# Padding the small matmuls and transposes of a streaming encoder step past 64 rows and columns

## The chip, the cores and the metric

One Trainium2 chip, and of it one core. The metric is the device time of one execution in microseconds. A core has five engines that run their own instruction streams and meet at semaphores: TensorE (PE in the profile, its weight loads PEld), VectorE (DVE), ScalarE (ACT), GpSimd (POOL) and SyncE (SP), which here issues the weight transfers.

## What is computed

One inference step of a one-layer encoder, for 16 meta tokens and 256 prompt frames (272 rows) and for 32 new frames of a running stream that has 128 cached frames. Together the kernel carries NT = 304 token columns (16 + 256 + 32); the 288 without the meta tokens are the queries (NQ), and the 304 with the 128 cached ones behind them are the keys (NKV = 432).

```python
h = rmsnorm(x);  p = h @ w_in                       # 4096 -> all branch inputs
q = rmsnorm(cq) @ w_q_up ; kv = ckv @ w_kv_up       # 16 heads: 128 + 64 rotary, 128 values
s = (q_nope.k_nope + q_pe.k_pe) * scale
s = where(chunk_of_query >= chunk_of_key, s, -inf)  # chunks of 64 frames, meta tokens first
attn = softmax(s) @ v
# mLSTM, 4 heads of 256 x 512: the chunkwise form of a gated recurrence; gives h and the states C, n, m
y = x + concat(attn * silu(z_A), mlstm * silu(z_B)) @ w_out
```

A prompt query sees the keys of its own chunk and of earlier ones, so in each block of 128 queries the first 64 must not see the last 64 keys. A new frame sees the meta tokens, the cache and the new frames, and not the prompt.

## The kernel before

**The big products.** All weights are float32. Each weight unit of 128 x 512 is fetched by SP (two units in one transfer), split by ACT into a high part (`whi`, L474) and by DVE into the rest (`wlo`, L844), and multiplied three times by `mm3` (L1278, L1281, L1282): high by high, high by rest, rest by high. One unit feeds 12 matmuls of 288 or 304 columns. ACT and DVE run three units ahead of PE (`AHEAD`), in the order of the units.

**The small products ride on hooks.** PE's program is a row of unit loops (`group`, `q_units`, `kv_units`), and after unit k the loop calls `hooks(k)`. Everything that is not a big product stands in such a hook, between two units, and PE runs it in program order:

- x tiles (`x_tile`, L1297 to L1305): before and during the first group, 32 times, the normalised rows are transposed in three pieces of 128, 128 and 48 rows (`TOK`).
- attention (`scores` L1482, `transposes` L1509, `weighted` L1522): for each of 16 heads. Eight pairs of heads are worked through in steps of 16 units, while the next pair's projections are made; within a step the scores of the two heads come after units 5 and 8, the transposes of the probabilities after 9 and 12, the weighted values after 11 and 13.
- mLSTM (`mlstm` L1582): for each of 4 heads, after units 1, 3, 6, 12, 22, 25 and 28 of the group that loads the next query and key columns.
- one-off pieces: the rotary key rows (L1448, L1468), the gate rows (L1568) and their columns (L1574, L1578).

These matmuls are on float32 operands, and each is issued as two PE instructions with a weight load of its own (x2 in the views); a transpose is one. The left number of a form such as `16*128 16x32` is the rows (contraction) and columns of the stationary operand, the right one the moving operand.

**The attention of one head.** For each of two query blocks of 128, `scores` adds three products: the non-rotary part (`qn`, L1494), the barred chunk (L1496: a row of ones for the first 64 queries by a row of -1e30, into the last 64 keys), and the rotary part (`qp` by `kpe2`, L1497). `kpe2[h]` holds the 64 rotary rows of the keys in head h's half of the partitions and zeros in the other half. The 32 new frames come as two pieces of 16 and 176 keys (L1503, L1505, L1506) with a stationary operand of 32 columns. DVE takes the row maxima (L1001), ACT the exponentials (L638), POOL multiplies by the inverse sums (L1815 to L1819), PE transposes the probabilities in eight pieces (L1514 to L1520), ACT and DVE copy them to `probT` (L646, L1016, L1017), and `weighted` (L1535) goes query block by query block over the key tiles:

```python
for cols, parts in (
        (slice(0, 128), ((0, P, 0), (1, TAIL, 416))),
        (slice(128, 256), ((0, P, 128), (1, P, 256), (2, TAIL, 544))),
        (slice(256, 288), ((0, TAIL, 672), (2, 48, 704), (3, P, 384)))):
    ... mm(bank[5][:, cols], vt[0:k, t, vh], probT[0:k, at:at + w], start=n == 0, ...)
```

`TAIL` is 16, so four of the eight matmuls contract over 16 or 48 rows only.

**The start.** ACT issues the loads of x (L459 to L464): the last 48 rows first (16 of the prompt, 32 of the new frames), then 16 meta and 112 prompt rows, then 128 prompt rows in two halves of 2048 columns. SP issues the first weight transfer when the last of them has landed (L367). ACT squares and sums the rows (L485 to L497), DVE scales them (L857), and PE's first x tile waits for that.

Of the kernel before, what the change touches and what calls it, by code (L numbers as in the profile page):

```python
# [7 lines left out]
D_MODEL = 4096  # L8
# [30 lines left out]
TAIL = C_SAMPLE - 256  # L39

# [60 lines left out]
def use(phase, bank, nth=0, i=0):  # L101
# [7 lines left out]
               ("cos", NT), ("sin", NT), ("causal_ind", 128), ("causal_neg", 64),  # L109
# [12 lines left out]
def shape_constants():  # L122
# [20 lines left out]
    part("causal_ind")[0, 0:CHUNK] = 1.0  # L143
    part("causal_neg")[0, :] = NEG
# [9 lines left out]
    return t, mask  # L154


def hymba_step(nc, x_prompt, x_sample, cache_ckv, cache_kpe, state_C, state_n, state_m, meta, norm_gain,
               w_in, b_ig, b_fg, q_a, w_qu, q_nope, q_rope, kv_a, k_rope, w_kvu, k_nope, ml_out, w_out,
               consts, mlmask,
# [6 lines left out]
    with ctx:  # L166
# [18 lines left out]
        def c(name, rows=P):  # L185
# [3 lines left out]
        ident, blockones, ones, rot, dup = c("ident"), c("blockones"), c("ones"), c("rot"), c("dup", 64)  # L189
# [23 lines left out]
        kpe2 = [sb2(f"kpe{h}", [P, NKV]) for h in range(2)]  # L213
        qn = sb2("qn", [P, 2, NQ])
        qp = sb2("qp", [P, NQ])
        kn = sb2("kn", [P, 2, NKV])
# [11 lines left out]
        prob = keep(pa)("prob", [P, 608])  # L228
        probT = keep(pa)("probT", [P, 736])
# [24 lines left out]
        Pt = sb3("Pt", [P, 512])  # L254
        Mb = sb3("Mb", [P, NT + 1])
        Mh = sb3("Mh", [ML_HEADS, NT + 1])
        rows = {n: sb3(n, [ML_HEADS, NT + 1]) for n in ("ig", "xf", "lf", "bsum", "crow", "Mrow", "mrow")}
# [6 lines left out]
        qw = sb3("qw", [P, 2, 48])  # L264
# [12 lines left out]
        mkT = keep(pm)("mkT", [P, 2, NT])  # L277
# [40 lines left out]
        kp_st, kp_zero, kp_rows, ck_out, ck_tail_out, kp_out = (sem(n) for n in (  # L318
            "kpe_stored", "kpe_zeroed", "kpe_rows", "ckv_out", "ckv_tail_out", "kpe_out"))
# [4 lines left out]
        v_ev = sem("v_evict")  # L324
        mx, ex, pn, pt_d = (sem(n) for n in ("neg_max", "exp_done", "probs_normed", "probT_minor"))
        mask_in, gb_in = sem("mask_in"), sem("gate_bias_in")
# [130 lines left out]
        def _(act):  # L457
            nc.scalar.preload_act_table_set("natural_log_exp_and_others")
            act.dma_start(xt[2][0:TAIL, :], x_prompt[0, 240:256, :]).then_inc(xrow_in[2], 16)  # L459
            act.dma_start(xt[2][TAIL:48, :], x_sample[0, :, :]).then_inc(xrow_in[2], 16)  # L460
            act.dma_start(xt[0][0:N_META, :], meta).then_inc(xrow_in[0], 16)
            act.dma_start(xt[0][N_META:P, :], x_prompt[0, 0:P - N_META, :]).then_inc(xrow_in[0], 16)
            for half, t in enumerate((1, 3)):
                act.dma_start(xt[1][:, XH[half]], x_prompt[0, 112:240, XH[half]]).then_inc(xrow_in[t], 16)  # L464
# [15 lines left out]
            for done, t in enumerate(X_ORDER):  # L480
                n = TOK[t][1]
                if t == 1:
                    act.wait_ge(xrow_in[1], 16)
                    act.wait_ge(xsq, 2)
                    nc.scalar.activation(junk[:, 0:D_MODEL // 2], xt[1][:, XH[0]], ACT.Square,  # L485
                                         accum_out=xss[:, 3:4]).then_inc(xsq, 1)
                    act.wait_ge(xrow_in[3], 16)
                    act.wait_ge(xsq, 3)
                    nc.scalar.activation(junk[:, 0:D_MODEL // 2], xt[1][:, XH[1]], ACT.Square,
                                         accum_out=xss[:, 1:2]).then_inc(xsq, 1)  # L490
# [100 lines left out]
            def v_evict(phase, i, n):  # L591

                for half, b in ((0, 1), (1, 2)):
                    act.wait_ge(full[b], use(phase, b, 1, i) + 1)
                    if half == 0:
                        nc.scalar.copy(vt[:, 0:2, :], bank[b][:, :].rearrange("p (a c) -> p a c", a=2))\  # L596
                          .then_inc(free[b], 1)
                    else:
                        nc.scalar.copy(vt[0:48, 2, :], bank[b][0:48, 0:256]).then_inc(v_ev, 1)
                        nc.scalar.copy(vt[:, 3, :], bank[b][:, 256:512]).then_inc(free[b], 1)  # L600
# [20 lines left out]
            def k_rstd(phase, i, j):  # L621
                for t in range(2):
                    b = 6 + t

                    if t == 0:
                        act.wait_ge(q_fin, 2 * j + 2)
                        act.wait_ge(qp_fin, j + 1)
                    rstd(rs2[:, t, :], bank[b][:, 0:NKV], 1.0 / NOPE, b, use(phase, b, 0, i), k_rs)

            def exps(phase, i, j, h):  # L630
# [4 lines left out]
                for t, (a, w, rows_) in enumerate(((0, 144, P), (144, 272, P), (416, 192, DEC))):  # L635
                    act.wait_ge(mx, 3 * hh + (2, 2, 3)[t])
                    src = bank[4][:, a:a + w] if t < 2 else bank[5][0:DEC, 0:w]
                    ins = nc.scalar.activation(prob[0:rows_, a:a + w], src, ACT.Exp, bias=nmax[0:rows_, t:t + 1],  # L638
                                               accum_out=psum_[0:rows_, t:t + 1])
                    ins.then_inc(ex, 1)  # L640

            def pt_main(phase, i, j, h):
# [3 lines left out]
                nc.scalar.copy(probT[:, 0:416], bank[6][:, 0:416]).then_inc(free[6], 1)  # L646
# [25 lines left out]

            with act.Fori(0, 6) as j:
# [23 lines left out]
            def row_hooks(k):  # L697
                if k == 4:

                    act.wait_ge(free[5], use("rows", 5) + 1)  # L700
                    R = rows
# [134 lines left out]
        def _(dve):  # L836
# [10 lines left out]
            for done, t in enumerate(X_ORDER):  # L847
                n = TOK[t][1]
                if done == 2:
# [3 lines left out]
                    ts_(xbias[:, :], xss[:, 3:4], 1.0 / D_MODEL, EPS, ALU.mult, ALU.add).then_inc(xbias_d, 1)  # L853
# [35 lines left out]
            nc.vector.memset(kpe2[0][64:P, :], 0.0).then_inc(kp_zero, 1)  # L889
            nc.vector.memset(kpe2[1][0:64, :], 0.0).then_inc(kp_zero, 1)  # L890
# [25 lines left out]
            def latent_norm(k):  # L916
# [5 lines left out]
                if k == 6:  # L922
# [4 lines left out]
                    dve.wait_ge(full[7], use("latent", 7) + 1)  # L927
                    nc.vector.tensor_copy(kpe2[0][0:64, NT:NKV], bank[7][0:64, 0:PAST]).then_inc(kp_st, 1)
# [5 lines left out]
            def latent(k):  # L934
# [12 lines left out]
                if k == 9:  # L947
                    dve.wait_ge(kp_n, 1)
                    dve.wait_ge(kp_zero, 2)
                    nc.vector.tensor_copy(kpe2[0][0:64, 0:NT], kpe_n[0:64, :]).then_inc(kp_st, 1)  # L950
                    nc.vector.tensor_copy(kpe2[1][64:P, 0:NT], kpe_n[64:P, :]).then_inc(kp_st, 1)
                if k == 11:
# [23 lines left out]
            def k_evict(phase, i, n, t):  # L976
                b = (3, 0)[t]
                dve.wait_ge(full[b], use(phase, b, (0, 1)[t], i) + 1)
                nc.vector.tensor_copy(kn[:, t, :], bank[b][:, 0:NKV]).then_inc(free[b], 1)
# [93 lines left out]
            def row_hooks(k):  # L1073
                if k == 3:
# [5 lines left out]
                    nc.vector.memset(R["crow"][:, :], 0.0).then_inc(r_v, 1)  # L1080
# [18 lines left out]
                if k == 7:  # L1099
# [6 lines left out]
                    nc.vector.memset(qw[:, :, :], 0.0).then_inc(qw_z, 1)  # L1106
                if k == 13:
# [8 lines left out]
            def mlstm(phase, i, h):  # L1116
                first = isinstance(h, int) and h == 0

                def hooks(k):
                    if k == 0:  # L1120
                        dve.wait_ge(free[6], use("rows", 6) + 1)
                        ts_(Mh[:, :], R["Mrow"][:, :], ident[0:ML_HEADS, ds(h, 1)], None, ALU.mult).then_inc(mh_d, 1)
# [49 lines left out]
                    if k == 19:  # L1172
# [3 lines left out]
                        for t, (_, n) in enumerate(MQT):  # L1176
# [96 lines left out]
        def _(pe):  # L1273
# [24 lines left out]
            def x_tile(k):  # L1298
                b = 4 + k % 4
                fill("x", b, k // 4)  # L1300
                for t, (c0, n) in enumerate(TOK):
# [142 lines left out]
            def latent(k):  # L1444
                if k == 1:
                    pe.wait_ge(free[0], use("narrow", 0) + 1)
                    fill("latent", 6)
                    mm(bank[6][:, 0:NT], dup, nraw[0:64, :], start=True, stop=True).then_inc(full[6], 1)  # L1448
# [15 lines left out]
                if k == 10:  # L1464
                    pe.wait_ge(kp_n, 1)
                    fill("latent", 7, 2)
                    for t, (c0, n) in enumerate(TOK):
                        ins = tr(bank[7][0:n, 64 * t:64 * t + 64], kpe_n[0:64, c0:c0 + n], ident[0:64, 0:64])  # L1468
# [13 lines left out]
            def scores(phase, i, j, h):  # L1482

                if h == 0:
                    pe.wait_ge(q_fin, 2 * j + 2)
                    pe.wait_ge(qp_fin, j + 1)
                    pe.wait_ge(kp_st, 3)
                    pe.wait_ge(free[7], use("latent", 7) + 1)
                pe.wait_ge(k_fin, 2 * j + h + 1)
                fill(phase, 4, h, i)  # L1490
                ind, neg = c("causal_ind"), c("causal_neg")
# [3 lines left out]

# [453 lines left out]
```

## Time and profile before

| | us |
|---|---|
| device time, median of 3 runs | 2207.32 (2206.52 to 2209.59) |
| span of the profiled execution, first to last instruction | 2203.5 |
| PE busy in it | 2158.0 (98%) |
| DVE, ACT, POOL busy | 1036.5, 897.3, 200.1 |
| DMA moved | 321.02 MB, mean 146 GB/s |
| granted TensorE clock | 0.996 |

The page shows no time of its own for the profiled execution beside its span. In the chain of waits a row is start, duration, and what the time went to: for PE the duration runs to the start of the next piece of PE's work, so the rows of a stretch add up to it. In the timeline a row is one instruction or a run of equal ones, with start and duration, and in brackets the idle time of that engine before it. A matmul's own duration there includes the way through the array and overlaps its neighbours.

### The profile page before, as it was taken

How to read it: one execution, taken by the hardware profiler on the slowest of the kernel's cores; microseconds unless marked ns; L12 is line 12 of the kernel's file. 1: busy time of each engine (PE TensorE's matmuls, PEld its weight loads, DVE VectorE, ACT ScalarE, POOL GpSimd, SP SyncE). 2: the span in 40 equal slices, each digit the busy share in tenths (PEclk: the TensorE clock that was granted, in tenths of full speed). 3: DMA queues.
4: the chain of work that ended last, by engine and by line, in shares of the span. 5: the costliest groups of instructions: out<-in, count | busy, mean ns of one | idle time of the engine just before them, and what ended most of it. 6: DMA issues, size and time to landing. Idle time of an engine off the chain costs nothing.

```text
span 2203.5 us, 41629 instructions
## 1 busy us (share of the span) xinstructions
PE 2158.0 (98%) x15350; PEld 2050.7 (93%) x15350; DVE 1036.5 (47%) x1851; ACT 897.3 (41%) x1759; POOL 200.1 (9%) x268
## 2 busy tenths in 40 slices
PE   4999999999999999999999999999999999999997
PEld 4999988888899889798897999999999999999997
DVE  4544554454444444344443544444444554444443
ACT  4443454444443333333343444444444553333332
POOL 1000122223210000000000100000000000000000
PEclk9999999999999999999999999999999999999999
DMA  6455442222235454454543655555555555555553
GB/s 191 138 165 156 116 124 79 74 89 82 88 113 163 123 150 139 123 156 115 152 144 111 174 166 164 168 162 163 167 165 162 166 179 181 181 181 182 183 176 116
DMA packets 189821, 321.02 MB, mean 146 GB/s; under 512 B 20408, under 2 KB 65552, under 8 KB 189296
## 3 DMA queue, kind: packets, MB, share of 16 engines
q1 hardware_dynamic: 182464, 296.92, 46.1%
q0 software_dynamic: 5360, 15.19, 2.0%
q10 hardware_dynamic: 1904, 7.60, 1.2%
q8 instruction: 67, 1.10, 0.2%
q14 instruction: 26, 0.21, 0.0%
HBM read 310.04 MB, written 9.62 MB: 145 GB/s over the span
## 4 chain that ended last, share of the span: by engine, by line
PE 97%; DMA 1%; ACT 0%; DVE 0%; issue 0%; POOL 0%; ACTq 0%; DVEq 0%; POOLq 0%; SPq 0%
PE bank L1278 28%; PE bank L1281 27%; PE bank L1282 27%; PE bank L1535 2%; PE bank L1674 1%; PE bank L1638 1%; DMA xt<-in_x_prompt_dram 1%; PE bank L1423 1%; PE bank L1424 1%; PE bank L1421 1%; PE bank L1497 1%; PE bank L1304 1%; PE bank L1438 1%; PE bank L1480 1%; PE bank L1494 1%; PE bank L1725 0%
## 5 line engine op out<-in xcount | busy, mean ns | idle before, releaser
L844 DVE TENSOR_TENSOR wlo<-raw,whi 128x512 fp32r<-128x512 f32 (+1 forms) x1256 | 815.3, 658 | 1033.7 <-ACT whi L474 1031.0
L474 ACT CAST whi<-raw 128x512 fp32r<-128x512 f32 (+1 forms) x1256 | 713.8, 577 | 1124.2 <-PE bank L1282 1070.2
L1278 PE MATMUL bank<-xhi,whi 128*128 128x288 f32 (+2 forms) x3104 | 936.7, 302 | 3.0 <-issue 2.3
L1282 PE MATMUL bank<-xhi,wlo 128*128 128x288 f32 (+2 forms) x3104 | 925.8, 298 | 0.0
L1281 PE MATMUL bank<-xlo,whi 128*128 128x288 f32 (+2 forms) x3104 | 924.6, 298 | 0.0
L1278 PEld LDWEIGHTS bank<-xhi,whi 128*128 128x128 f32 (+1 forms) x3104 | 585.1, 189 | 12.0 <-issue 7.0
L1281 PEld LDWEIGHTS bank<-xlo,whi 128*128 128x128 f32 (+1 forms) x3104 | 585.3, 189 | 0.9 <-issue 0.2
L1282 PEld LDWEIGHTS bank<-xhi,wlo 128*128 128x128 f32 (+1 forms) x3104 | 584.2, 188 | 0.0
L1278 PE MATMUL bank<-mhi,whi 128*128 128x288 f32 x1024 | 303.9, 297 | 0.0
L1281 PE MATMUL bank<-mlo,whi 128*128 128x288 f32 x1024 | 302.5, 295 | 0.0
L1282 PE MATMUL bank<-mhi,wlo 128*128 128x288 f32 x1024 | 302.5, 295 | 0.0
L1278 PEld LDWEIGHTS bank<-mhi,whi 128*128 128x128 f32 x1024 | 193.2, 189 | 0.5
L1281 PEld LDWEIGHTS bank<-mlo,whi 128*128 128x128 f32 x1024 | 193.1, 189 | 0.0
L1282 PEld LDWEIGHTS bank<-mhi,wlo 128*128 128x128 f32 x1024 | 192.7, 188 | 0.0
L1278 PE MATMUL bank<-cqhi,whi 128*128 128x288 f32 x288 | 91.2, 317 | 1.4 <-ACT vt L596 0.7
L1282 PE MATMUL bank<-cqhi,wlo 128*128 128x288 f32 x288 | 85.0, 295 | 0.0
L1281 PE MATMUL bank<-cqlo,whi 128*128 128x288 f32 x288 | 84.8, 295 | 0.0
L1278 PEld LDWEIGHTS bank<-cqhi,whi 128*128 128x128 f32 x288 | 54.3, 188 | 9.0 <-issue 4.3
L1281 PEld LDWEIGHTS bank<-cqlo,whi 128*128 128x128 f32 x288 | 54.5, 189 | 1.3 <-issue 1.2
L1282 PEld LDWEIGHTS bank<-cqhi,wlo 128*128 128x128 f32 x288 | 54.4, 189 | 0.0
L1907 POOL DMA_DIRECT2D out_dram<-ytok x24 | 13.0, 541 | 390.7 <-DVE ytok L1251 388.0
L1535 PE MATMUL bank<-probT,vt 128*128 128x128 f32 (+4 forms) x256 | 42.7, 290 | 0.0
(304 smaller groups left out, 1432.0 us busy)
## 6 DMA issues: line engine op xcount, KB each, us to landing
raw<-in_w_in_dram SPq DMA_DIRECT2D x316, 512.0 KB, 3.8
raw<-in_w_out_dram SPq DMA_DIRECT2D x128, 512.0 KB, 3.8
raw<-in_w_in_dram SPq DMA_DIRECT2D x140, 256.0 KB, 3.0
raw<-in_w_q_up_dram SPq DMA_DIRECT2D x48, 384.0 KB, 3.3
raw<-in_w_kv_up_dram SPq DMA_DIRECT2D x16, 512.0 KB, 3.8
xres<-in_x_prompt_dram POOLq DMA_DIRECT2D x16, 256.0 KB, 5.1
out_dram<-ytok POOLq DMA_DIRECT2D x16, 256.0 KB, 3.0
xt<-in_x_prompt_dram ACTq DMA_DIRECT2D x2, 1024.0 KB, 19.1
```

Of the source, the lines that this page charges most:

```text
L474: ins = nc.scalar.copy(hi, src)
L844: ins = tt(lo, src, hi.bitcast(f32), ALU.subtract)
L1278: ins = mm(out, w_hi, m_hi, start=start, stop=False, **kw)
L1281: mm(out, w_hi, m_lo, start=False, stop=False, **kw)
L1282: return mm(out, w_lo, m_hi, start=False, stop=stop, **kw)
L1304: ins = tr(bank[b][:, c0:c0 + n], xt[t][0:n, k * P:(k + 1) * P], ident[0:n, 0:n])
L1421: mm(out, ckhi[:, k, cs], vcols(whi), start=k == 0 and half == 0, stop=False, skip_group_check=True)
L1423: mm(out, cklo[:, k, cs], vcols(whi), start=False, stop=False, skip_group_check=True)
L1424: ins = mm(out, ckhi[:, k, cs], vcols(wlo), start=False, stop=last, skip_group_check=True)
L1438: mm(bank[b][:, 0:NQ], ones if t < 2 else blockones, sq3[:, t, :], start=True, stop=True)\
L1480: mm(bank[b][:, 0:NKV], ones, sq2[:, t, :], start=True, stop=True).then_inc(full[b], 1)
L1535: ins = mm(bank[5][:, cols], vt[0:k, t, vh], probT[0:k, at:at + w], start=n == 0, stop=n == len(parts) - 1)
```

## The change

- **Attention scores.** The barred chunk has no matmul of its own: a table `barred` from the host is put into three spare rows of `kpe2[h]` (the -1e30 rows) and of a new `qpm[h]` (the ones), in the half of the partitions that held zeros. `qpm[h]` holds the turned rotary query of head h alone, so POOL writes it in two halves of 64 rows. The 32 new frames' scores are made in one piece of 192 keys with a stationary operand of 72 columns (40 of no use), for which `kn` and `kpe2` carry a copy of the 16 meta keys behind the other 432 columns; DVE writes that copy (one 16-column instruction more per head in `k_norm`).
- **Weighted values** go by key tile: four matmuls of 128 rows with 288, 192, 96 and 32 query columns. `prob` and `probT` have a new layout with zeros, set once by POOL, where a query block doesn't reach a key.
- **Transposes** of the probabilities: still eight, with 72 rows where there were 32, and two of 128 columns where there were 16.
- **x rows** are dealt as 104, 100 and 100 instead of 128, 128 and 48; the loads follow.
- **mLSTM**: the third key and query tile has 72 rows or columns instead of 48, 128 rows instead of 4 in the broadcast of the row maxima; POOL zeroes the padding once.
- The one-off pieces are widened in the same way. `v_evict` on ACT takes two copies instead of three.

```diff
+X_TOK = [(0, 104), (104, 100), (204, 100)]
+WIDE = 72
+NKX = NKV + N_META
+PROB = [(0, N_META + P), (256, C_SAMPLE), (560, NKX - 256)]
+PROB_COLS = 864
...
@block.scalar
-            act.dma_start(xt[2][0:TAIL, :], x_prompt[0, 240:256, :]).then_inc(xrow_in[2], 16)
-            act.dma_start(xt[2][TAIL:48, :], x_sample[0, :, :]).then_inc(xrow_in[2], 16)
+            act.dma_start(xt[2][0:68, :], x_prompt[0, 188:256, :]).then_inc(xrow_in[2], 16)
+            act.dma_start(xt[2][68:100, :], x_sample[0, :, :]).then_inc(xrow_in[2], 16)
             act.dma_start(xt[0][0:N_META, :], meta).then_inc(xrow_in[0], 16)
-            act.dma_start(xt[0][N_META:P, :], x_prompt[0, 0:P - N_META, :]).then_inc(xrow_in[0], 16)
+            act.dma_start(xt[0][N_META:104, :], x_prompt[0, 0:88, :]).then_inc(xrow_in[0], 16)
             for half, t in enumerate((1, 3)):
-                act.dma_start(xt[1][:, XH[half]], x_prompt[0, 112:240, XH[half]]).then_inc(xrow_in[t], 16)
+                act.dma_start(xt[1][0:100, XH[half]], x_prompt[0, 88:188, XH[half]]).then_inc(xrow_in[t], 16)
...
-                        act.wait_ge(qp_fin, j + 1)
+                        act.wait_ge(qp_fin, 2 * j + 2)
...
-                nc.scalar.copy(probT[:, 0:416], bank[6][:, 0:416]).then_inc(free[6], 1)
+                nc.scalar.copy(probT[:, 0:320], bank[6][:, 0:320]).then_inc(free[6], 1)
...
@block.vector
             def k_norm(j, t):
                 dve.wait_ge(k_rs, 2 * j + t + 1)
-                stt(kn[:, t, :], kn[:, t, :], G[:, G_KN:G_KN + 1], rs2[:, t, :], ALU.mult, ALU.mult)\
+                stt(kn[:, t, NKV:NKX], kn[:, t, 0:N_META], G[:, G_KN:G_KN + 1], rs2[:, t, 0:N_META],
+                    ALU.mult, ALU.mult).then_inc(k_fin, 1)
+                dve.wait_ge(k_fin, 4 * j + 2 * t + 1)
+                stt(kn[:, t, 0:NKV], kn[:, t, 0:NKV], G[:, G_KN:G_KN + 1], rs2[:, t, :], ALU.mult, ALU.mult)\
...
-                nc.vector.tensor_copy(probT[0:TAIL, 416:704], bank[7][0:TAIL, 0:288]).then_inc(pt_d, 1)
-                nc.vector.tensor_copy(probT[0:48, 704:736], bank[7][0:48, 288:320]).then_inc(free[7], 1)
+                nc.vector.tensor_copy(probT[:, 320:512], bank[7][:, 64:256]).then_inc(pt_d, 1)
+                nc.vector.tensor_copy(probT[0:48, 512:608], bank[7][0:48, 320:416]).then_inc(free[7], 1)
...
@block.tensor, scores
                 for q0, at, keys in ((0, 0, N_META + P), (P, 144, C_SAMPLE)):
                     out = bank[4][:, at:at + keys]
                     mm(out, qn[:, h, q0:q0 + P], kn[:, h, 0:keys], start=True, stop=False)
-                    mm(bank[4][:, at + keys - CHUNK:at + keys], ind, neg, start=False, stop=False)
-                    ins = mm(out, qp[:, q0:q0 + P], kpe2[h][:, 0:keys], start=False, stop=True)
+                    ins = mm(out, qpm[h][:, q0:q0 + P], kpe2[h][:, 0:keys], start=False, stop=True)
...
-                for a, k0, w in ((0, 0, N_META), (N_META, 256, NKV - 256)):
...
+                out = bank[5][0:WIDE, 0:NKX - 256]
+                at = h * NQ + SEQ
+                mm(out, qn_[:, at:at + WIDE], kn[:, h, 256:NKX], start=True, stop=False)
+                mm(out, qpm[h][:, SEQ:SEQ + WIDE], kpe2[h][:, 256:NKX], start=False, stop=True).then_inc(full[5], 1)
@block.tensor, transposes
-                tr(bank[7][0:TAIL, 0:128], prob[:, 128:144], ident)
-                tr(bank[7][0:TAIL, 128:256], prob[:, 400:416], ident)
-                tr(bank[7][0:TAIL, 256:288], prob[0:DEC, 416:432], ident[0:DEC, 0:DEC])
-                tr(bank[7][0:48, 288:320], prob[0:DEC, 432:480], ident[0:DEC, 0:DEC]).then_inc(full[7], 1)
+                tr(bank[7][:, 0:128], prob[:, a + P:a + 256], ident)
+                tr(bank[7][:, 128:256], prob[:, b + P:b + 256], ident)
+                tr(bank[7][0:48, 256:384], prob[:, b + 256:b + 304], ident)
+                tr(bank[7][0:48, 384:384 + WIDE], prob[0:WIDE, d:d + 48], some).then_inc(full[7], 1)
@block.tensor, weighted
+                for t, q0, w, at in ((0, 0, 288, 0), (1, 64, 192, 320), (2, 192, 96, 512), (3, 256, 32, 288)):
+                    ins = mm(bank[5][:, q0:q0 + w], vt[:, t, vh], probT[:, at:at + w], start=t == 0, stop=t == 3,
+                             skip_group_check=True)
@block.tensor, mlstm
+                keys = (P, P, WIDE)
+                asks = (112, P, WIDE)
-                        mm(bank[4][:, 0:NT + 1], ones[0:ML_HEADS, :], Mh[:, :], start=True, stop=True)\
+                        mm(bank[4][:, 0:NT + 1], ones, Mh[:, :], start=True, stop=True)\
...
@block.gpsimd
+            for h in range(2):
+                nc.gpsimd.memset(kpe2[h][:, :], 0.0).then_inc(rope_zero, 1)
+                nc.gpsimd.memset(qpm[h][:, :], 0.0).then_inc(rope_zero, 1)
+            pool.wait_ge(rope_zero, 4)
+            for h, r in ((0, 64), (1, 0)):
+                pool.dma_start(qpm[h][r:r + 3, 0:NQ], barred[:, 0:NQ]).then_inc(barred_in, 16)
+                pool.dma_start(kpe2[h][r:r + 3, :], barred[:, NQ:NQ + NKX]).then_inc(barred_in, 16)
...
-                tt(qp[:, :], rope1[:, 0:NQ], rs3[:, 2, :], ALU.mult).then_inc(qp_fin, 1)
+                for h in range(2):
+                    s = slice(64 * h, 64 * h + 64)
+                    tt(qpm[h][s, 0:NQ], rope1[s, 0:NQ], rs3[s, 2, :], ALU.mult).then_inc(qp_fin, 1)
...
+            nc.gpsimd.memset(probT[:, 512:608], 0.0).then_inc(pt_zero, 1)
+            nc.gpsimd.memset(prob[:, :], 0.0).then_inc(prob_zero, 1)
             k_square("bulk0", 0, 0)
...
+            for pad in (rows_["mrow"][:, :], Mh[:, :], kws[:, 2:4, :], vtok[:, 2, :], Pt[:, 464:464 + WIDE],
+                        mkT_[:, 2 * NT:NT + 256 + WIDE]):
+                nc.gpsimd.memset(pad, 0.0).then_inc(ml_zero, 1)
```

## Rows read from the trace of the kernel before

**Rows 1.** The page: busy times, and the chain that ended last by engine.

```profile
PE 2158.0 (98%) x15350; PEld 2050.7 (93%) x15350; DVE 1036.5 (47%) x1851; ACT 897.3 (41%) x1759; POOL 200.1 (9%) x268
...
PE 97%; DMA 1%; ACT 0%; DVE 0%; issue 0%; POOL 0%; ACTq 0%; DVEq 0%; POOLq 0%; SPq 0%
```

**Rows 2.** By stretch: length, busy PE, PEld, DVE, ACT, POOL; clock, DMA share, GB/s.

```profile
24.00:125.00 101.00, 97.10 (x652) 88.63 (x653) 53.98 (x90) 46.43 (x90) 1.64 (x3) 1.00 0.51 146
318.00:640.00 322.00, 322.00 (x2205) 284.56 (x2203) 152.68 (x391) 148.13 (x424) 79.37 (x97) 1.00 0.30 88
```

**Rows 3.** Chain of waits, one head's scores: start, duration, what.

```profile
323.39 0.24 PE bank L1494 x2
...
326.14 0.33 PE bank L1278
326.47 0.13 PE bank L1281
```

**Rows 4.** Timeline of the weight loads in those scores: idle time before each.

```profile
325.17 0.14 PEld L1503 LDWEIGHTS bank<-kn,qn 128*32 128x32 f32 x2 [0.36 <-issue]
...
326.07 0.19 PEld L1278 LDWEIGHTS bank<-cqhi,whi 128*128 128x128 f32 x1 [0.28 <-issue]
```

**Rows 5.** Chain of waits, one head's transposes of the probabilities.

```profile
334.07 0.33 PE bank L1514 x3
...
335.04 0.33 PE bank L1278
```

**Rows 6.** Chain of waits, one head's weighted values.

```profile
337.63 2.51 PE bank L1535 x16
340.14 0.28 PE bank L1278
```

**Rows 7.** Chain of waits, two hooks without idle time before a weight load.

```profile
744.80 1.31 PE bank L1621 x12
...
351.77 1.46 PE bank L1438 x6
```

**Rows 8.** Timeline, a weight load of 72 columns in the narrow units.

```profile
268.21 0.14 PEld L1278 LDWEIGHTS bank<-xhi,whi 128*72 128x72 f32 x1
```

**Rows 9.** Chain of waits, one x tile in the first group.

```profile
46.93 0.41 PE bank L1304 x3
47.34 0.33 PE bank L1278
```

**Rows 10.** Chain of waits, the first mLSTM head's hooks.

```profile
733.00 0.71 PE bank L1592 x2
...
737.80 1.88 PE bank L1611 x12
...
755.93 5.41 PE bank L1638 x12
...
764.66 0.33 PE bank L1278
...
781.22 2.04 PE bank L1665 x12
...
788.37 5.74 PE bank L1674 x12
...
799.22 1.91 PE bank L1681 x4
...
803.27 0.33 PE bank L1278
```

**Rows 11.** The loads of x: chain of waits, and busy times by stretch.

```profile
3.34 20.81 DMA xt<-in_x_prompt_dram
...
20.00:24.20 4.20, 0.00 (x0) 0.00 (x0) 1.93 (x1) 4.07 (x6) 0.00 (x0) 1.00 0.88 354
```

**Rows 12.** Timeline of POOL and PE, the second pair's first head.

```profile
372.57 0.76 POOL L1819 TENSOR_SCALAR prob<-prob,pinv 32x192 f32<-32x192 f32 x1
...
375.62 0.49 PE L1514 MATMUL bank<-con,prob 128*128 128x128 f32 x3
```

More of the change, by code:

```diff
@@ L153, in shape_constants @@
         mask[:rows, at:at + width] = (s[:, None] <= q[None, :]) & same
-    return t, mask
+    barred = np.zeros((3, NQ + NKX), np.float32)
+    for r, (q0, q1, k0) in enumerate(((0, CHUNK, N_META + CHUNK), (P, P + CHUNK, N_META + P + CHUNK), (SEQ, NQ, 256))):
+        barred[r, q0:q1] = 1.0
+        barred[r, NQ + k0:NQ + k0 + (CHUNK if r < 2 else TAIL)] = NEG
+    return t, mask, barred
 def hymba_step(nc, x_prompt, x_sample, cache_ckv, cache_kpe, state_C, state_n, state_m, meta, norm_gain,
                w_in, b_ig, b_fg, q_a, w_qu, q_nope, q_rope, kv_a, k_rope, w_kvu, k_nope, ml_out, w_out,
-               consts, mlmask,
+               consts, mlmask, barred,
                y_p, y_s, ckv_p, kpe_p, C_p, n_p, m_p, ckv_s, kpe_s, C_s, n_s, m_s):
@@ L212, in hymba_step @@
         cklo = sb2("cklo", [P, KC, NKV], f32r)
-        kpe2 = [sb2(f"kpe{h}", [P, NKV]) for h in range(2)]
-        qn = sb2("qn", [P, 2, NQ])
+        kpe2 = [sb2(f"kpe{h}", [P, NKX]) for h in range(2)]
+        qn_ = sb2("qn", [P, SEQ + NQ + WIDE])
+        qn = qn_[:, 0:2 * NQ].rearrange("p (h n) -> p h n", h=2)
         qp = sb2("qp", [P, NQ])
-        kn = sb2("kn", [P, 2, NKV])
+        qpm = [sb2(f"qpm{h}", [P, SEQ + WIDE]) for h in range(2)]
+        kn = sb2("kn", [P, 2, NKX])
         vt = sb2("vt", [P, 4, 2 * V_HEAD])
@@ L594, in v_evict @@
                     act.wait_ge(full[b], use(phase, b, 1, i) + 1)
[L595 to L600, printed above, removed]
+                    nc.scalar.copy(vt[:, 2 * half:2 * half + 2, :], bank[b][:, :].rearrange("p (a c) -> p a c", a=2))\
+                      .then_inc(free[b], 1)
             def latent(k):
@@ L634, in exps @@
                     act.wait_ge(full[7], use(phase, 7, h, i) + 1)
-                for t, (a, w, rows_) in enumerate(((0, 144, P), (144, 272, P), (416, 192, DEC))):
+                for t, (b, c0, n) in enumerate(((4, 0, P), (4, 144, P), (5, 0, DEC))):
                     act.wait_ge(mx, 3 * hh + (2, 2, 3)[t])
[L637 to L640, printed above, removed]
+                    at, w = PROB[t]
+                    nc.scalar.activation(prob[0:n, at:at + w], bank[b][0:n, c0:c0 + w], ACT.Exp,
+                                         bias=nmax[0:n, t:t + 1], accum_out=psum_[0:n, t:t + 1]).then_inc(ex, 1)
             def pt_main(phase, i, j, h):
@@ L1447, in latent @@
                     fill("latent", 6)
-                    mm(bank[6][:, 0:NT], dup, nraw[0:64, :], start=True, stop=True).then_inc(full[6], 1)
+                    mm(bank[6][:, 0:NT], dup, nraw[:, :], start=True, stop=True).then_inc(full[6], 1)
                 if k == 5:
@@ L1557, in attention @@
                 return hooks
+            pe.wait_ge(kp_st, 5)
+            pe.wait_ge(free[7], use("latent", 7) + 1)
+            pe.wait_ge(barred_in, 16 * 4)
+            pe.wait_ge(qn_zero, 1)
+            pe.wait_ge(prob_zero, 1)
+            pe.wait_ge(pt_zero, 1)
             with pe.Fori(0, 7) as j:
@@ L1814, in norm_probs @@
                 apart()
-                ts_(prob[:, 0:144], prob[:, 0:144], pinv[:, 0:1], None, ALU.mult).then_inc(pn, 1)
-                ts_(prob[:, 144:416], prob[:, 144:416], pinv[:, 1:2], None, ALU.mult).then_inc(pn, 1)
-                pool.wait_ge(free[5], use(phase, 5, h, i) + 1)
-                apart()
-                ts_(prob[0:DEC, 416:608], prob[0:DEC, 416:608], pinv[0:DEC, 2:3], None, ALU.mult).then_inc(pn, 1)
+                for t, (at, w) in enumerate(PROB):
+                    if t == 2:
+                        pool.wait_ge(free[5], use(phase, 5, h, i) + 1)
+                        apart()
+                    n = DEC if t == 2 else P
+                    ts_(prob[0:n, at:at + w], prob[0:n, at:at + w], pinv[0:n, t:t + 1], None, ALU.mult).then_inc(pn, 1)
             q_square("bulk0", 0, 0)
```

139 lines of the change are left out of this document (67 added, 72 removed).

## The prediction

> **What bounds the kernel now.** Read the page first: PE is busy 98% of the span, the other engines half of it or less, and the chain that ended last is PE for 97% [rows 1]. Then the stretches: in the attention pairs (318 to 640 us) PE is busy without a break at full granted clock, while DVE and ACT are below half, and the DMA engines at 0.30 [rows 2]. So time is won only where PE's own program gets shorter, and whatever other engines do beside it is free until PE waits for it. Third, the chain of waits inside one head: from 323.39 to 326.14 the scores take 2.75 us, and the first big matmul after them holds PE for 0.33 us where its neighbour takes 0.13 [rows 3]; with those 0.20 the scores cost 2.95 us. Fourth, the weight loads of that stretch: where the stationary operand goes from 128 columns to 32 the load is issued 0.36 us after the one before it ended, and going back 0.28 us [rows 4]. Nothing is named that it waits for, so PE itself holds the load until the array is empty, and the matmul behind it then also waits for the load. The same shows where the rows go from 128 to 16, 32 or 48. These holes are counted as busy PE, and they are what the change goes for.
>
> **Prices.** Two hooks have no such hole [rows 7]. Six float32 passes of 288 columns take 1.46 us: 0.243 each, 0.845 ns per column. Twelve transposes take 1.31 us: 0.109 each, which I also take as the floor for any pass with a 128-column weight load. For a 72-column load I take 72/128 of it, 0.061; it counts only under the one-column products. That 72 columns leave no hole is seen in the narrow units, whose loads follow one another with no idle time [rows 8]. That 72 rows leave none is not shown; the bounds are no gain for those pieces, and the full one. I take the full gain, since the trace's pieces of 112 rows (L1665) and its 72-column loads flow.
>
> **Part by part.**
> - *Scores*, 16 heads: 2.95 now [rows 3]. After: four passes of 144 columns (0.49), four of 272 (0.92), four of 192 (0.65), 2.06. Saved 0.89. A pass of 144 costs 0.12 in the row, as the price says.
> - *Transposes*, 16: from 334.07 to 335.04, 0.97, and 0.20 on the next matmul, 1.17 [rows 5]. After: eight at 0.109, 0.87. Saved 0.30.
> - *Weighted values*, 16: 2.51 and 0.08 more on the next matmul (0.28 for a usual 0.20 with 432 columns), 2.59 [rows 6]. After: two passes of 288 (0.49), two of 192 (0.32), four at the load floor (0.44), 1.25. Saved 1.34.
> - Per head 2.53, by 16: **40.5 us**.
> - *x tiles*: 0.41 and 0.20, 0.61 [rows 9]; after, three at 0.109, 0.33. Saved 0.28. The first four of 32 stand before the first weights and are hidden there: 28 by 0.28, **7.8 us**.
> - *mLSTM*, per head [rows 10]: L1592 0.71 against two passes of 305 columns, 0.51: 0.20. L1611 1.88 and 0.20 against 1.82: 0.26. L1638 to L1654, 755.93 to 764.66 and 0.20, 8.93, against 16 passes of 512 (6.92) and 16 one-column products, ten of them at 0.061 (1.26): 0.75. L1665 2.04 and 0.20 against 12 transposes, 1.31: 0.93. L1674 5.74 and 0.20 against 12 passes of 512, 5.19: 0.75. L1681 to L1690, 799.22 to 803.27 and 0.20, 4.25, against 1.73 and 16 at the floor (1.74): 0.78. Together 3.67, by 4 heads: **14.7 us**. The one-off pieces happen once and are left out.
> - *Load of x*: the bytes are the same, but the loads have 68, 88 and 100 rows where they had 16, 112 and 128, and may spread worse over the DMA engines. Everything waits for them: they are 20.81 us of the chain [rows 11]. Bounds: nothing, and as much again, 21 us. I take +3: an uneven deal of whole rows (5 of 68 to the fullest of 16 engines instead of 4.25, 6 instead of 5.5, twice 7 instead of 6.25) loads the fullest by a tenth, 2 us, and the first 100 rows now end later than the first 48 did, ahead of an ACT pass.
> - *Added beside PE*: POOL's memsets and four small loads stand ahead of work for which it has long been ready (it is busy 1.64 of 101 us in that stage, and idle for most of the pair stage [rows 2]); the two halves of the turned query add one POOL instruction (taken at L1819's 0.76 us [rows 12]), behind which ACT's next key norm waits; the 16-column copy adds one short DVE instruction ahead of the scores. DVE and ACT are half idle there and run three units ahead of PE; without that cover it would be about 1 us in each of 8 pairs. I take +1 in all, bounds 0 and 8.
>
> **Sum**: 40.5 + 7.8 + 14.7 = 63.0 saved, 4 given back: 59 us. The span 2203.5 becomes 2144.5; the page gives no other time for that execution, and the median of the runs stands 3.8 us above the span, so 2207.3 becomes **2148 us**.
>
> **Rivals.**
> - *Few engines carry x.* If a load is dealt only to as many engines as divide its rows, 68 rows go to 4, 88 to 11, 100 to 10. The fullest engine then carries 28 rows of 16 KB and 20 half rows, twice the 19 rows of now. At today's mean pace that is 21 us more. At the pace that the engines reach at the end of the load, 354 GB/s or 22 GB/s each [rows 11], its 620 KB take 28 us and cost about 6 more. In the middle, 13: 2207.3 - 63 + 13 + 1 = 2158 us. For: at the start the chain is nothing but this load. Against: the early pace is far below the late one, so fewer engines may each run faster. The Trainium skill states such a rule (DMA: Bandwidth & Descriptors, on why a DMA increments its semaphore by 16: the largest number up to 16 that divides both sides' slowest dimension, 100 partitions giving 10, and on the hardware queues the lowest-numbered engines). No run here shows it: every load of x in this trace has a multiple of 16 rows.
> - *72 rows are not enough.* If they still empty the array, the 72-row transposes and the last three mLSTM hooks gain nothing: 16 by 0.30 and 4 by 2.5, 15 us less gain, 2163 us. Against: 112 rows and 72 columns flow.
> - *The softmax chain takes PE's place partly.* POOL's last multiplication of the second pair's first head ends at 373.33 and PE's transposes start at 375.6 [rows 12], 2.3 us of slack. The scores of the other head between them give up 0.89 of it. If the chain grew by 1.9 us, each of 16 heads would wait 0.5: 8 us, 2156 us.
> - *The softmax chain becomes the bound, slower than before.* The same place: beyond 1.4 us of growth each microsecond costs 16. To eat the 59 us of gain it must grow by 5.1 us per head; at 6 us the kernel stands at 2222. For: the probabilities lie in a wider tile. Against: each POOL instruction there still works on 144, 272 and 192 columns.
>
> **Chances.** About 0.2% (4 us) is what a measurement of this kernel can tell from no change. Forecast 0.57; few engines 0.28; 72 rows 0.05; softmax partly 0.07; softmax as the bound 0.02; something else 0.01. All but the last two are faster by far more than 4 us: faster 0.97, same 0.01, slower 0.02. The range reaches from 2139 (no loss at the start, none from the added waits, and some 4 us from the one-off pieces and rounding) to 2165, which takes in the few-engines case up to 18 us and the 72-row case.
>
> **What the profile after would show.** PE's instructions fall from 15350 by 18 per head (10 in the scores, 8 in the weighted values) to 15062, DVE's and ACT's busy times stay. In the chain of waits one head's scores take 2.06, its weighted values 1.25, its transposes 0.87, and the big matmul behind a hook 0.13 and not 0.33; the loads of 72 columns or rows have no idle time "issue" before them. The start shows in the chain's first row: 20.81 us for x if the rows are dealt evenly, 27 or more if few engines carry them, and PE's first x tile as much later. The forecast is wrong if PE shows idle time before L1514's successor or the scores (a chain behind POOL), if 72-row loads still wait, or if the sections shrink as told and the span doesn't, which would put the time into the start.

## The result, and the profile after

The changed kernel takes **2192.72 us** (median of 4 runs, 2192.25 to 2194.14), the kernel before, on the same chip, 2206.92 us (4 runs, 2205.22 to 2209.59): ratio 0.9938, 95% interval 0.9926 to 0.9949. That is faster by 14 us, where 59 were forecast, and above the forecast's range (2139 to 2165). The profiled execution took 2192.28 us with a span of 2190.7.

**What got shorter did so as forecast.** First the chain of waits through one x tile, one head's scores, its weighted values and two of the first mLSTM head's hooks, in the changed kernel (start, duration, what):

```profile
59.62 0.27 PE bank L1323 x3
59.89 0.16 PE bank L1297
...
335.87 0.24 PE bank L1510 x2
336.11 0.24 PE bank L1511 x2
336.36 0.46 PE bank L1510 x2
336.82 0.46 PE bank L1511 x2
337.28 0.33 PE bank L1517 x2
337.60 0.33 PE bank L1518 x2
337.93 0.13 PE bank L1297
...
347.93 1.18 PE bank L1545 x8
349.11 0.28 PE bank L1297
...
751.65 1.11 PE bank L1684 x12
...
757.72 5.16 PE bank L1693 x12
```

The scores run from 335.87 to 337.93, 2.06 us, and the big matmul behind them takes its plain 0.13 instead of 0.33 [rows 3]. The weighted values take 1.18 and 0.08 on the next matmul, 1.26 [rows 6]; the x tile 0.27 and 0.03, 0.30 [rows 9]. L1684, the transposes of the mLSTM's output, now take 1.11 and L1693 5.16 [rows 10]. Over all heads the pair stage and the group behind it are 40.9 us shorter, and the first group 8.5.

**Two losses stand against that.** The first is the start. The load of x in the chain, and the stretches around it (length, busy PE, PEld, DVE, ACT, POOL; granted clock, DMA share, GB/s), in the changed kernel:

```profile
3.39 42.29 DMA xt<-in_x_prompt_dram
...
45.75 4.74 DMA raw<-in_w_in_dram
...
53.28 0.61 PE bank L1297
```

```profile
12.00:32.00 20.00, 0.00 (x0) 0.00 (x0) 0.00 (x0) 0.94 (x1) 0.00 (x0) 1.00 0.66 139
32.00:45.60 13.60, 0.39 (x1) 0.18 (x1) 4.72 (x3) 9.37 (x10) 0.00 (x0) 1.00 0.23 89
```

The load takes 42.29 us where it took 20.81 [rows 11], and the first big matmul starts at 53.28 us, 21.4 later than before (31.88). What to see is the share in the last stretch: 0.23 of 16 DMA engines (3.7 of them) are busy at 89 GB/s, where the last 4.2 us of the load before ran at 0.88 and 354 GB/s [rows 11]. Some 1.2 MB of x's 5.0 are still to come there, and few engines bring them. How many each load has can be counted. Up to 46 us the queue that carries x (q10) moves these packets (number, MB, share), first before, then after:

```profile
q10 hardware_dynamic: 528, 4.98, 42.3%
```

```profile
q10 hardware_dynamic: 471, 4.98, 49.0%
```

In the trace each whole or half row of x is one packet, 432 before and 404 after. What is left are packets of 4 bytes, 96 and 67: 16 for each of the six loads before, and 4, 16, 16, 11, 10 and 10 after, the rival's numbers of engines for 68, 32, 16, 88, 100 and 100 rows.

The second loss stood nowhere in the sum. By the end of gate group 1 (1222.6 us) the changed kernel is 39.3 us ahead; groups 2 to 9, whose code the change doesn't touch, take 52.5 to 55.8 us each instead of 51.0, and give back 26.2. From group 10 on both kernels run alike. The chain of waits of the changed kernel at 1274 us, then stretches of it:

```profile
1273.76 4.67 issue
1278.42 0.61 PE bank L1297
1279.03 0.24 PE bank L1300
...
1383.33 3.85 issue
```

```profile
1278.40:1288.00 9.60, 9.58 (x52) 9.58 (x53) 2.77 (x4) 2.71 (x5) 0.00 (x0) 0.68 0.30 72
1288.00:1300.00 12.00, 12.00 (x92) 12.00 (x92) 5.26 (x8) 4.73 (x8) 0.00 (x0) 1.00 0.58 165
```

In the kernel before, gate groups 2 and 3 run without a break at full clock, with the loop's first return between them:

```profile
1261.90:1312.80 50.90, 50.90 (x385) 50.90 (x385) 24.70 (x37) 21.11 (x37) 4.02 (x4) 1.00 0.58 166
1312.90:1363.80 50.90, 50.90 (x385) 50.90 (x385) 24.70 (x37) 21.14 (x37) 4.02 (x4) 1.00 0.59 165
```

In the changed kernel TensorE stands still for 4.67 us, and "issue" says that it waited for no semaphore. Behind that the granted clock is 0.68 over 9.6 us, full and half speed mixed: a big matmul takes 0.24 us instead of 0.13. There are four such idle times (4.67, 3.85, 4.20 and 4.31, together 17.0 us), 108 us apart: the loop over gate groups 1 to 10 (L1725) runs two groups in each of five turns, and each stands at one of its four returns. The other 9.2 us of the 26.2 go to the lower clock behind them.

What else happens there is seen in the DMA queues of the stretch from 1330 to 1600 us (packets, MB, share of 16 engines), first before, then after:

```profile
q1 hardware_dynamic: 22963, 44.25, 57.2%
q14 instruction: 2, 0.02, 0.0%
```

```profile
q1 hardware_dynamic: 22088, 42.58, 54.6%
q8 instruction: 22, 0.36, 0.5%
q14 instruction: 1, 0.01, 0.0%
```

Queue 8 brings TensorE's instructions: in code that runs straight on it moves a packet of 16,384 bytes for every 256 or so of TensorE's instructions. Before, it moved nothing in this stretch; now 22 packets.

### The profile page after: what moved, and what is told of

It reads as the page before. It is cut to its first block, busy times and chain, and to the rows that moved or that the text cites. A ratio compares the mean times of both kernels' runs of the same rounds, so it can differ in the third digit from the quotient of the medians.

```text
span 2190.7 us, 41123 instructions
## 1 busy us (share of the span) xinstructions
PE 2102.0 (96%) x15062; PEld 2040.3 (93%) x15062; DVE 1041.0 (48%) x1868; ACT 892.6 (41%) x1751; POOL 214.9 (10%) x292
## 4 chain that ended last, share of the span: by engine, by line
PE 95%; DMA 2%; issue 1%; DVE 0%; ACT 0%; POOL 0%; ACTq 0%; DVEq 0%; POOLq 0%; SPq 0%
PE bank L1297 28%; PE bank L1300 28%; PE bank L1301 28%; DMA xt<-in_x_prompt_dram 2%; PE bank L1693 1%; PE bank L1656 1%; PE bank L1545 1%; PE bank L1443 1%; PE bank L1442 1%; PE bank L1440 1%; PE bank L1457 1%; PE bank L1499 1%; PE bank L1510 1%; PE bank L1511 1%; PE bank L1745 0%
## 5 line engine op out<-in xcount | busy, mean ns | idle before, releaser
L1297 PE MATMUL bank<-xhi,whi 128*128 128x288 f32 (+2 forms) x3104 | 942.0, 303 | 24.4 <-issue 21.8
L1297 PEld LDWEIGHTS bank<-xhi,whi 128*128 128x128 f32 (+1 forms) x3104 | 589.7, 190 | 29.5 <-issue 24.4
L1850 POOL TENSOR_SCALAR prob<-prob,pinv 128x144 f32<-128x144 f32 (+2 forms) x48 | 41.0, 868 | 116.6 <-DVE pinv L1028 116.6
```

Source lines behind the costliest of these rows:

```text
L1297: ins = mm(out, w_hi, m_hi, start=start, stop=False, **kw)
L1850: ts_(prob[0:n, at:at + w], prob[0:n, at:at + w], pinv[0:n, t:t + 1], None, ALU.mult).then_inc(pn, 1)
```

## Experiments

The theory from here on: TensorE holds a few packets of its instructions. The loop has 1609 of them (counted in the trace from return to return), 6.3 packets, and so lies in seven or eight, depending on where in a packet it begins. In the changed kernel it begins 139 instructions earlier than before (counted in the trace up to the loop, each earlier loop once), and that tips it over what can be held. Whether few engines carry x is tested beside it.

**1 and 2. Move the loop, and nothing else.** Waits that are already met are put on TensorE's queue behind its first transpose; the program puts two of them into one instruction. In the changed kernel:

```diff
+            for _ in range(278):            # 139 instructions
+                pe.wait_ge(const_in, 16)
```

> The changed kernel with 139 more instructions on TensorE's queue, all of them waits that are already met, set behind its first transpose, where TensorE has nothing to do until x is scaled. No work changes; every later instruction stands 139 places further on, so that the loop over the gate groups begins at the same place modulo 256 as in the kernel before (256 instructions of 64 bytes are one 16 KB packet of queue 8). Theory (placement of the loop): from the second iteration on the loop needs no instruction packets, as in the kernel before; the four idle times of TensorE of 3.9 to 4.7 us at the loop's return go, and with them the stretches at a granted clock of 0.94 to 0.97; gates 2 to 9 take 51.0 us each instead of 52.5 to 55.8. Time 2192.7 - 26 = 2167 us (2164 to 2170). The two returns of the loop over the mLSTM heads idle 1.0 to 1.2 us again instead of 2.3 to 2.5, worth another 2 to 3 us at most. Rival (the idle times and the lower clock come from what the engines do there, weights or buffers that are late): the same work in the same order, so 2192 to 2194 us.

Measured: 2166.44 us (2164.99 to 2169.86), ratio to before 0.9819 (0.9802 to 0.9835). Its gate groups 2 to 9 take 50.99 each, and the gain stands although the first big matmul starts 5.6 us later (58.84; experiment 2 shows why). The returns between the mLSTM heads still wait, 1.4 and 1.6 us, where the changed kernel's wait 2.3 and 2.5. In the kernel before, 117 instructions (234 waits) at the same place:

> The kernel before with 117 such met waits at the same place: its gate loop then begins at the place modulo 256 that it has in the changed kernel. Theory (placement): TensorE idles some 4 us at each of the four returns of the loop, queue 8 moves packets all through it, the granted clock falls behind each idle time, and the kernel takes 2206.9 + 26 = 2233 us (2228 to 2238). Rival (late weights or buffers, which only the changed kernel has): 2206 to 2209 us.

Measured: 2247.48 us (2245.93 to 2248.61), ratio 1.0189 (1.0172 to 1.0206), 42 us more instead of 26. From the times at which the groups end: 26.2 in the gate groups as expected, 7.0 at the returns between the mLSTM heads and behind them, and 8.5 at the start. The last I had taken for free. TensorE's waits (group, cause, total us, times, longest) in the moved kernel before:

```profile
PE bank L1278 <- issue: 22.9, 8, 4.5
PE bank L1306 <- issue: 12.3, 1, 12.3
```

The second line is the added waits themselves, 12.3 us in front of the first x tile: a met wait costs TensorE some 0.105 us, and the constants, behind which they stand, land only at 24 us. The first line holds the returns: in the kernel before they were two, 2.3 us in all. So a kernel whose work is that of before, to the last matmul, shows the loss of the changed one.

**3 and 4. The same where the waits cost nothing, and by one whole packet.** They now stand ahead of the wait for the constants, on a semaphore that is set at 1 us:

```diff
+            for _ in range(278):            # 512 in the other kernel: 256 instructions
+                pe.wait_ge(eps_set, 1)
             pe.wait_ge(const_in, 16)
```

> As the first shifted kernel, but with the 139 met waits ahead of the wait for the constants, where they run while TensorE waits for the load of x (each takes 0.1 us, 15 us in all, beside a load of 42). Theory (placement, waits hidden): gates 2 to 9 at 51.0 us each and the first big matmul at 53 us as in the changed kernel: 2192.7 - 26 - 4 = 2163 us (2160 to 2166), the 4 from the shorter returns between the mLSTM heads. Rival (the loss went for another reason than the place, by the later start for one): 2190 us or more.

> The same with 256 waits instead of 139: every later instruction is moved by one whole 16 KB packet, so the gate loop begins at the same place modulo 256 as in the changed kernel. The waits take 27 us, still beside the load of x. Theory (the place within a packet decides): the four idle times of about 4 us stay, gates 2 to 9 take 52.5 to 55.8 us, and the time is 2191 to 2195 us. Rival (any shift, or the waits themselves, end the loss): 2161 to 2167 us.

Measured: 2162.18 us (2160.51 to 2162.28; ratio 0.9800, 0.9783 to 0.9816) for 139, 2193.24 us (2192.92 to 2194.30; ratio 0.9944, 0.9928 to 0.9961) for 256. TensorE's waits with 139, and queue 8 on its page:

```profile
PE bank L1297 <- issue: 2.1, 2, 1.1
```

```profile
q8 instruction: 67, 1.10, 0.2%
```

and the same two of the kernel with 256:

```profile
PE bank L1297 <- issue: 23.7, 6, 4.9
```

```profile
q8 instruction: 105, 1.72, 0.3%
```

A shift of 139 brings queue 8 back to the 67 packets that it has in the kernel before (the changed kernel has 104), and takes 30 us off; a shift of 256 changes nothing but that one packet more. This tells the place within a packet from every cause that any delay, or the waits themselves, would remove as well.

**5. Write the loop out.** No instruction is added; TensorE's five turns stand one behind the other.

```diff
-            with pe.Fori(0, 5) as g:
+            for g in range(5):
```

> The changed kernel with the five iterations of TensorE's loop over gate groups 1 to 10 written out one behind the other; the work and its order stay, no instruction is added. Theory (what costs is the return to instructions that are no longer held): queue 8 then moves a packet every 16 us all through these groups, but there is no return, so no idle time of 4 us and no lower clock behind it; gates 2 to 9 take 51.0 us each and the time is 2192.7 - 26 = 2167 us (2164 to 2170). Rival (the packets themselves cost, by taking DMA or the queue's time): still 2190 us or more. Rival (late weights): 2192 to 2194 us.

Measured: 2165.82 us (2165.15 to 2167.07), ratio 0.9818 (0.9801 to 0.9834). The stretch from 1330 to 1600 us of this kernel, its queues and its engines:

```profile
q8 instruction: 16, 0.26, 0.4%
```

```profile
1330.00:1600.00 270.00, 270.00 (x2036) 270.00 (x2035) 130.71 (x190) 111.58 (x190) 20.04 (x20) 1.00 0.57 166
```

Sixteen packets move through the stretch, TensorE is busy in all 270 us of it, at full clock. So the packets are not what costs; the return to instructions that have to be fetched again is.

**6 and 7. The rows of x.** First tiles of 112, 96 and 96 rows in the changed kernel, so that every load has a multiple of 16 rows:

```diff
-X_TOK = [(0, 104), (104, 100), (204, 100)]
+X_TOK = [(0, 112), (112, 96), (208, 96)]
-            act.dma_start(xt[2][0:68, :], x_prompt[0, 188:256, :]).then_inc(xrow_in[2], 16)
+            act.dma_start(xt[2][0:64, :], x_prompt[0, 192:256, :]).then_inc(xrow_in[2], 16)
...
```

> The changed kernel with x in tiles of 112, 96 and 96 rows instead of 104, 100 and 100, so that its loads have 64, 32, 16, 96 and 96 rows instead of 68, 32, 16, 88 and 100. Bytes, number of loads and TensorE's instructions stay the same. Theory (x is carried by few DMA engines where the rows don't divide by 16): the load of x ends at 20 to 22 us instead of 42.3, the first big matmul starts at 31 to 33 us instead of 53.3, and the time falls by 20 to 22 us to 2171 to 2173 us, with the gate groups as slow as in the changed kernel. Rival (the load is late from its order, or from the new waits at the start): 2192 to 2194 us.

Measured: 2173.63 us (2172.62 to 2174.98), ratio 0.9852 (0.9836 to 0.9868): 19.1 us taken back, 0.6 short of the range expected. The start of this kernel in the chain:

```profile
3.91 24.37 DMA xt<-in_x_prompt_dram
...
36.01 0.61 PE bank L1297
```

24.37 is far from 42.29, and still above the 20 to 22 expected; the first big matmul, too, is later than the 31 to 33 expected. The other way round, the 104, 100 and 100 rows, with their loads and transposes, in the kernel before:

```diff
-                for t, (c0, n) in enumerate(TOK):
+                for t, (c0, n) in enumerate(X_TOK):
...
-            act.dma_start(xt[2][0:TAIL, :], x_prompt[0, 240:256, :]).then_inc(xrow_in[2], 16)
+            act.dma_start(xt[2][0:68, :], x_prompt[0, 188:256, :]).then_inc(xrow_in[2], 16)
...
```

> The kernel before with the changed kernel's x tiles alone: 104, 100 and 100 rows, with their loads and transposes; heads and mLSTM stay, and TensorE's number of instructions too, so the gate loop stays where it is. Theory (few DMA engines carry x): the load of x ends 20 to 22 us later, the x tiles give 0.30 for 0.61 us in 28 places, 8.5 us: 2206 + 21 - 8.5 = 2218.5 us (2216 to 2222). Rival (the late start comes from what else the change loads and clears at the start): 2206 - 8.5 = 2197.5 us.

Measured: 2221.78 us (2220.21 to 2224.26), ratio 1.0070 (1.0053 to 1.0087). The load of x in its chain, and the first big matmul:

```profile
3.34 43.79 DMA xt<-in_x_prompt_dram
...
54.65 0.61 PE bank L1279
```

The late start comes with the rows alone, without any other part of the change, and this part alone makes the kernel slower.

**8. Both causes together.**

> Both edits together: 112, 96 and 96 rows and the 139 met waits. The two losses lie in different stages, so they should add: 2192.7 - 21 - 26 = 2146 us (2143 to 2149), close to the sum of the first forecast. If either cause is only partly right, the sum falls short by that part.

Measured: 2154.32 us (2152.27 to 2157.10), ratio 0.9768 (0.9752 to 0.9785), 8 us short of the sum. Both gains are there (gate groups at 50.99); the added waits, placed as in 1, are now in the way: TensorE idles 14.7 us before its first x tile, and the first big matmul starts at 46.15, 10 later than in kernel 6.

**9. Is 72 enough, and 64 too little?**

```diff
-WIDE = 72
+WIDE = 64
```

> The changed kernel with 64 where it pads to 72 rows or columns (the scores and transposes of the last 48 queries, the mLSTM's last tiles); number, order and place of the instructions stay. Theory (TensorE empties the array on going to 64 or fewer rows or columns and back): the holes come back in these pieces, about 0.3 us for each way: in 16 heads some 0.6 in the scores and 0.3 in the transposes, in 4 mLSTM heads some 2.5: 14 + 10 = 24 us more, 2217 us (2208 to 2225). Rival (the holes come at 48 and 32, and 64 would do): 2191 to 2194 us.

Measured: 2224.54 us (2221.37 to 2228.80), ratio 1.0090 (1.0072 to 1.0107), slower than before the change. The chain through the same scores and the same two mLSTM hooks in this kernel:

```profile
336.62 0.46 PE bank L1511 x2
337.08 0.47 PE bank L1517 x2
337.55 0.33 PE bank L1518 x2
...
767.22 2.09 PE bank L1684 x12
...
774.42 5.74 PE bank L1693 x12
```

With 64 the products of the 32 new frames take 0.47 and 0.33 instead of twice 0.33, and the big matmul behind them again waits: its weight load shows 0.28 us idle with cause "issue". L1693 is back at the 5.74 of before, L1684 at 2.09 against 2.04 [rows 10]. Per head the scores take 0.34 longer and the transposes 0.54 (expected 0.6 and 0.3), per mLSTM head all hooks 3.8 (expected 2.5): 16 by 0.88 and 4 by 3.8 are 29 us. The 72 is what removes the holes.

**10. The version that follows.** Tiles of 96, 128 and 80 rows (loads of 48, 32, 16, 80 and 128 rows), and both of TensorE's loops, over the gate groups and over mLSTM heads 1 to 3, written out:

```diff
+X_TOK = [(0, 96), (96, 128), (224, 80)]
-            with pe.Fori(0, 3) as h:
+            for h in range(3):
-            with pe.Fori(0, 5) as g:
+            for g in range(5):
...
```

> The changed kernel with x tiles of 96, 128 and 80 rows (loads of 48, 32, 16, 80 and 128 rows, all of them multiples of 16, and the last ones again over all partitions) and with TensorE's loops over gate groups 1 to 10 and over mLSTM heads 1 to 3 written out. Theory: the load of x ends at 20 to 22 us behind its issue (96 rows at a time took 24.4), worth 20 to 21 us; no return in the gate groups, worth 26; no return between the mLSTM heads, worth 4 to 5: 2192.7 - 21 - 26 - 4.5 = 2141 us (2138 to 2145). Rival on the start (it is the number of partitions written, not the number of engines, that set the 24.4): the same 2141; if neither, 2145. Rival on the loops (written-out code waits for its packets as well): 2150 or more.

Measured: **2137.28 us** (2136.27 to 2139.89), ratio to before **0.9689** (0.9673 to 0.9705), 55 us below the changed kernel and 0.7 below the range expected. Its chain, by engine and at the start:

```profile
PE 97%; DMA 1%; DVE 0%; ACT 0%; issue 0%; ACTq 0%; POOL 0%; DVEq 0%; POOLq 0%; SPq 0%
```

```profile
3.73 22.08 DMA xt<-in_x_prompt_dram
...
33.18 0.61 PE bank L1297
```

The times at which the groups end give where the span's 54.1 us against the changed kernel come from: 20.1 at the start (0.8 of it lost again in the first group), 8.5 at the mLSTM heads, 26.2 in the gate groups. No idle time with cause "issue" is left among TensorE's longest waits. The mLSTM loop gave 8.5 where 4.5 was expected: its two idle times in the changed kernel are 4.8 us, and the query and key groups behind the returns are another 1.6 us longer each, with a granted clock of 0.72 and 0.71 in the 6 us behind each return.

## Why the prediction failed, step by step

- **The holes of small operands** (scores, transposes, weighted values, x tiles, mLSTM: 63.0 forecast). Right, with no term off by much. Per head 0.89, 0.38 and 1.33 us against 0.89, 0.30 and 1.34; x tiles 0.31 against 0.28; mLSTM 3.9 per head against 3.67. From the ends of the groups 40.9 for the heads and 8.5 for the x tiles, and with 15.6 from the mLSTM's hooks 65.0 us. PE's instructions are 15062, as told.
- **72 rows are not enough**: it was the rival's step "if they still empty the array", and they don't; 64 would (experiment 9).
- **The added waits beside PE (+1)** and both rivals on the softmax chain: no such wait is seen. A turn of the loop over the pairs takes 36.7 us instead of 41.7, 5.0 less, close to two heads' gains (5.2), and among TensorE's longest waits none is for the probabilities.
- **Failed: the load of x (+3, bounds 0 and 21).** The step was "an uneven deal of whole rows", 16 engines of which the fullest carries a tenth more. Measured 21.4 at the first big matmul, the upper bound. The rival with chance 0.28 was the right one, and within it the price at today's mean pace (21), not the middle (13). The argument against it, that few engines may each run faster, is refuted: the fullest engine's 620 KB in 42.29 us are 15 GB/s, as its 19 rows (311 KB) in 20.81 us were before, and even in the last stretch 89 GB/s over 3.7 engines are 24 each, no more than the 25 of before. The rule that the Trainium skill gives (DMA: Bandwidth & Descriptors, section "Why a DMA increments its semaphore by 16 and not by 1"), the largest number up to 16 that divides both sides' rows, agrees: loads of 68, 88 and 100 rows take 42 to 44 us, multiples of 16 take 20.8 to 24.4.
- **Failed: a term that was not in the sum at all.** "PE's instructions fall to 15062" was told as a gain and a thing to look for; that every later instruction thereby stands elsewhere had no price. It cost 26.2 us in the gate groups, and 2.5 at the two returns between the mLSTM heads, whose idle times are 4.8 us instead of 2.3. In all, the mLSTM groups and gate group 0 gained only 11.3 us, where their hooks are 15.6 shorter. Most of the other 1.8 us is one stretch at lower clock more than the kernel before has there: 0.72 from 1164 to 1170 us, in gate group 0. Its cause is open, and it is no return: experiment 10, which has no return there, shows 0.72 in that group as well (1137.5 to 1143.5 us). The trace of before held the sign, unread: queue 8 moved a packet every 15 to 22 us where code runs straight, and none from 1300 to 1722 us. That gap says that a loop of 6.3 packets was held whole, and that this could be lost.
- **The sum.** With the start at its upper bound, the loop's 26.2 and these 4, the 65.0 saved become 13, and the span fell by 12.8. With both removed, experiment 10 stands at 2137, 11 below the forecast: 4 were allowed there for losses that it hardly has, 2 more were saved at the holes, some 4 that the mLSTM groups cost in the kernel before too are gone (2.3 us of idle time at the returns, the rest mostly lower clock), and that kernel itself took 2204.68 beside it, 2.6 less than the 2207.3 the forecast started from.

## What to carry to other kernels

Before a change that adds or removes instructions ahead of a long loop, look at the instruction queue's packets: a loop during which they stop is held whole, and some hundred instructions more or fewer in front of it (117 and 139 here) can end that, with several microseconds of idle time and a lower clock at each return. Writing the loop out is the cure that doesn't depend on the place. Give each load of a tile a multiple of 16 rows, and choose tile sizes for that first; pad small operands past 64 rows and columns where the big products have 128, and count on some 0.3 us for each way in and out.

## What was not expected of the hardware

- **A loop's place decides whether TensorE fetches it again.** The Trainium skill (Runtime: NRT & Kernel Launch, section "Instruction fetch mechanics") gives 16 KiB blocks of 256 instructions, 128 KiB for TensorE, refilled in order, and warns that a taken branch may have to fetch its target. The blocks agree: a packet has 16,384 bytes, and a shift of 256 instructions changes nothing (2193.24 against 2192.72 us). Its remark that only two such blocks are held (32 KiB), if it is meant for TensorE too, doesn't fit here: in the kernel before, four returns over more than six packets moved none. By its 128 KiB, eight blocks, an estimate is that seven packets of loop and one ahead of it fit, and eight of loop don't; how many are held was not measured by itself.
- **A return that fetches costs 3.9 to 4.9 us of idle time** in the gate loop and 1.0 to 2.7 in the mLSTM loop, over all kernels here. The mLSTM loop has 1855 instructions, 7.2 packets, and queue 8 moves packets at its returns in every kernel that has them. What sets the difference is open.
- **The idle time is paid again in clock**: behind 17.0 us of it another 9.2 went to TensorE running at 1.2 GHz for a while (granted clock 0.68 in the 9.6 us behind the first).
- **A wait that is already met is not free on TensorE**: 139 of these instructions, of two waits each, took 14.7 us, some 0.105 each.
- **Loads of 96 rows took 24.4 us where the mix with 128 took 22.1**, for the same bytes, all in multiples of 16 rows. The tiles also came in other sizes and order, so the cause stays open.
